# A table of values for each query block, in two or three chunks, with its own transposes and value products

## The diff under test

Each query block gets its own table of values, as wide as its band: 9 x 24 keys in chunks of 5 and 4 rows (120 and 96 keys) for the outer blocks, 9 x 32 keys in three chunks of 3 rows (96 keys) for the inner ones. That is 10 chunks a pair of heads in place of 6 that two blocks share. A value product covers one block, both parts: 2 x 64 = 128 columns. The padding of the probabilities goes; the upper partitions of the value tables are zeroed once instead. The load of the residual input moves to a later place in the queue.

```diff
-SPAN = 40
-SPAN_START = [BAND_START[0], BAND_START[2]]
-CHUNK_ROWS = 3
-CHUNKS = KEY_ROWS // CHUNK_ROWS
-CK = CHUNK_ROWS * SPAN
+CHUNK_ROWS = [[5, 4], [3, 3, 3], [3, 3, 3], [5, 4]]
+CHUNKS = [len(rows) for rows in CHUNK_ROWS]
+SLOT = [sum(CHUNKS[:j]) for j in range(BLOCKS + 1)]
+SLOTS, MAX_CHUNKS = SLOT[BLOCKS], max(CHUNKS)
+CK = max(rows[0] * w for rows, w in zip(CHUNK_ROWS, BAND))
+PART_ROWS = min(rows[1] * w for rows, w in zip(CHUNK_ROWS, BAND))
+def chunk_keys(j, g):
+    first = sum(CHUNK_ROWS[j][:g]) * BAND[j]
+    return slice(first, first + CHUNK_ROWS[j][g] * BAND[j])
...
-        pt = sb("pt", [P, CHUNKS, 2, 2, 2, OWN_ROWS * QB], F32R)
-        vs = sb("vs", [P, 2, CHUNKS, 2 * 2, HD], F32R)
+        pt = sb("pt", [P, 2, MAX_CHUNKS, 2, 2, OWN_ROWS * QB], F32R)
+        vs = sb("vs", [P, SLOTS, 2 * 2, HD], F32R)
...
-                v4 = v_d.rearrange("(g r t) d -> r t g d", g=CHUNKS, r=CHUNK_ROWS)
-                for j, start in enumerate(SPAN_START):
-                    for r in range(CHUNK_ROWS):
-                        src = v4[r, start:start + SPAN, :, i * P:(i + 1) * P]
-                        sp.dma_start(vb[SPAN * r:SPAN * r + SPAN, i % 2, j], src).then_inc(v_in[i % 2], 16)
+                v3 = v_d.rearrange("(r t) d -> r t d", t=GRID)
+                for j in range(BLOCKS):
+                    row = 0
+                    for g, rows in enumerate(CHUNK_ROWS[j]):
+                        src = v3[row:row + rows, BAND_START[j]:BAND_START[j] + BAND[j], i * P:(i + 1) * P]
+                        sp.dma_start(vb[0:rows * BAND[j], i % 2, SLOT[j] + g, :], src).then_inc(v_in[i % 2], 16)
+                        row += rows
...
-                if (name, i) == ("ZB", 1):
+                if (name, i) == ("YA", 2):
+                    sp.wait_ge(st_done, 3)
                     sp.dma_start(own_x, xo_d.rearrange("(t p) d -> p t d", p=P)).then_inc(own_in, 16)
...
+            nc.vector.memset(vb[PART_ROWS:P], 0.0).then_inc(pad_ok, 1)
...
             def turn(i, j):
                 claim(("T", i, j))
                 pe.wait_ge(p_ok, BLOCKS * i + j + 1)
-                for g in range(CHUNKS):
-                    mm = nc.tensor.transpose(bank_of(("T", i, j))[0:CK, g * P:(g + 1) * P], tt[:, j, g * CK:(g + 1) * CK], ident)
+                for g in range(CHUNKS[j]):
+                    keys = chunk_keys(j, g)
+                    mm = nc.tensor.transpose(bank_of(("T", i, j))[0:keys.stop - keys.start, g * P:(g + 1) * P], tt[:, j, keys],
+                                             ident)
...
-                for hd in range(2):
-                    for g in range(CHUNKS):
-                        mm = nc.tensor.matmul(bank_of(("O", i, j0))[:, hd * 2 * P:(hd + 1) * 2 * P],
-                                              vs[0:CK, j0 // 2, g, 2 * hd:2 * hd + 2, :].rearrange("p x d -> p (x d)"),
-                                              pt[0:CK, g, hd].rearrange("p s j q -> p (s j q)"), start=(g == 0),
-                                              stop=(g == CHUNKS - 1))
+                for j in (j0, j0 + 1):
+                    for hd in range(2):
+                        out = bank_of(("O", i, j0))[:, hd * 2 * P:(hd + 1) * 2 * P].rearrange("p (s j q) -> p s j q", s=2, j=2)
+                        for g in range(CHUNKS[j]):
+                            rows = chunk_keys(j, g).stop - chunk_keys(j, g).start
+                            mm = nc.tensor.matmul(out[:, :, j % 2, :],
+                                                  vs[0:rows, SLOT[j] + g, 2 * hd:2 * hd + 2, :].rearrange("p x d -> p (x d)"),
+                                                  pt[0:rows, j % 2, g, hd], start=(g == 0), stop=(g == CHUNKS[j] - 1))
```

More of the change, by code:

```diff
@@ L211, in build @@
         ws = sb("ws", [P, NS, 2, D], F32R)
-        pt = sb("pt", [P, CHUNKS, 2, 2, 2, OWN_ROWS * QB], F32R)
-        vs = sb("vs", [P, 2, CHUNKS, 2 * 2, HD], F32R)
-        vs_parts = vs[:].rearrange("p j g x d -> p (j g) x d")
-        vs_hi_part, vs_lo_part = vs_parts[0:CK, :, 0:4:3, :], vs_parts[0:CK, :, 1:3, :]
+        pt = sb("pt", [P, 2, MAX_CHUNKS, 2, 2, OWN_ROWS * QB], F32R)
+        vs = sb("vs", [P, SLOTS, 2 * 2, HD], F32R)
+        vs_hi_part, vs_lo_part = vs[0:CK, :, 0:4:3, :], vs[0:CK, :, 1:3, :]
         osum = sb("osum", [P, P])
         raw = sb("raw", [P, NS, D])
-        work = sb("work", [P, 21820])
+        work = sb("work", [P, 21336])
         at = [0]
@@ L252, in build @@
         osq, oms, ors = small[:, 32:36], small[:, 36:38], small[:, 38:40]
-        own_x = take(2 * D).rearrange("p (t d) -> p t d", t=2)
         fg = take(D)
@@ L291, in build @@
         t_at = at[0]
-        tt = take(BLOCKS * KEY_ROWS * SPAN).rearrange("p (j n) -> p j n", j=BLOCKS)
+        tt = take(BLOCKS * max(KEYS)).rearrange("p (j n) -> p j n", j=BLOCKS)
         vb_at = at[0]
-        vb = take(2 * 2 * CHUNKS * P).rearrange("p (b j g d) -> p b j g d", b=2, j=2, g=CHUNKS)
+        vb = take(2 * SLOTS * P).rearrange("p (b n d) -> p b n d", b=2, n=SLOTS)
         diag = work[:, vb_at:vb_at + TT * P]
@@ L301, in build @@
         dln = work[:, ln_at + (KT + 1) * OWN:ln_at + (KT + 2) * OWN]
+        own_x = work[:, ln_at:ln_at + 2 * D].rearrange("p (t d) -> p t d", t=2)
         res = work[:, k_at:k_at + 2 * D].rearrange("p (t d) -> p t d", t=2)
         sqj = work[:, c_at:c_at + CH]
-        assert ln_at + (KT + 2) * OWN <= bt_end and at[0] <= 21820
+        assert ln_at + (KT + 2) * OWN <= bt_end and at[0] <= 21336
         bank = {n: ctx.enter_context(nc.psum_tensor(n, [P, CH], F32))
@@ L369, in probs_of, with turned, turned_in @@
         def probs_of(j):
-            at_col = BAND_START[j] - SPAN_START[j // 2]
-            return tt[:, j, :].rearrange("p (r w) -> p r w", w=SPAN)[:, :, at_col:at_col + BAND[j]]
+            return tt[:, j, 0:KEYS[j]]
+        def turned(j, part):
+            return pt[0:chunk_keys(j, 0).stop, j % 2, 0:CHUNKS[j], :, part, :]
+        def turned_in(i, j):
+            return bank_of(("T", i, j))[0:chunk_keys(j, 0).stop, 0:CHUNKS[j] * P].rearrange("p (g h q) -> p g h q", h=2,
+                                                                                            g=CHUNKS[j])
         def table_of(tables, kd):
@@ L480, in _ @@
             sp.wait_ge(xn_ok, KT)
+            sp.wait_ge(pad_ok, 1)
             load_values(0)
@@ L526, in split_values_lo @@
                 pool.wait_ge(vs_hi, i + 1)
-                nc.gpsimd.tensor_tensor(vs_lo_part, vb[0:CK, i % 2].rearrange("p j g (h d) -> p (j g) h d", d=HD),
+                nc.gpsimd.tensor_tensor(vs_lo_part, vb[0:CK, i % 2].rearrange("p n (h d) -> p n h d", d=HD),
                                         vs_hi_part.bitcast(F32), ALU.subtract).then_inc(vs_lo, 1)
@@ L545, in _ @@
                 if p == 8:
[L547 to L550, removed]
                     biases(0)
@@ L653, in take_turned @@
                         act.wait_ge(pv_done, 2 * i + j0 // 2)
-                    nc.scalar.activation(pt[0:CK, :, :, 0, j % 2, :], bank_of(("T", i, j))[0:CK, 0:CHUNKS * P].rearrange(
-                        "p (g h q) -> p g h q", g=CHUNKS, h=2), ACT.Copy).then_inc(pt_hi, 1)
+                    nc.scalar.activation(turned(j, 0), turned_in(i, j), ACT.Copy).then_inc(pt_hi, 1)
             def split_values_hi(i):
-                act.wait_ge(v_in[i % 2], 16 * 2 * CHUNK_ROWS * (i // 2 + 1))
+                act.wait_ge(v_in[i % 2], 16 * SLOTS * (i // 2 + 1))
                 if i:
                     act.wait_ge(pv_done, 2 * i)
-                nc.scalar.activation(vs_hi_part, vb[0:CK, i % 2].rearrange("p j g (h d) -> p (j g) h d", d=HD),
+                nc.scalar.activation(vs_hi_part, vb[0:CK, i % 2].rearrange("p n (h d) -> p n h d", d=HD),
                                      ACT.Copy).then_inc(vs_hi, 1)
@@ L923, in scores @@
                 nc.vector.tensor_tensor_reduce(
-                    out=probs_of(j), in0=bank_of(("S", i, j))[:, 0:KEYS[j]].rearrange("p (r w) -> p r w", w=BAND[j]),
-                    in1=table_of(bt[i % 2], KIND[j]), scale=1.0,
+                    out=probs_of(j), in0=bank_of(("S", i, j))[:, 0:KEYS[j]],
+                    in1=bt[i % 2][:, KIND_AT[KIND[j]]:KIND_AT[KIND[j] + 1]], scale=1.0,
                     scalar=3e38, op0=ALU.add, op1=ALU.min, accum_out=mn[:, j:j + 1]).then_inc(bank_free(("S", i, j))[0], 1)
@@ L930, in take_turned_lo @@
                     dve.wait_ge(pt_hi, BLOCKS * i + j + 1)
-                    nc.vector.tensor_tensor(pt[0:CK, :, :, 1, j % 2, :], bank_of(("T", i, j))[0:CK, 0:CHUNKS * P].rearrange(
-                        "p (g h q) -> p g h q", g=CHUNKS, h=2), pt[0:CK, :, :, 0, j % 2, :].bitcast(F32), ALU.subtract).then_inc(
-                            bank_free(("T", i, j))[0], 1)
+                    nc.vector.tensor_tensor(turned(j, 1), turned_in(i, j), turned(j, 0).bitcast(F32), ALU.subtract).then_inc(
+                        bank_free(("T", i, j))[0], 1)
             def inverse(i, j):
@@ L1288, in turn @@
```

(8 more changed lines are left out.)

## What the kernel has to compute

```python
k_band = lax.dynamic_slice_in_dim(k, rs, kh, axis=1)[:, :, key_col]
v_band = lax.dynamic_slice_in_dim(v, rs, kh, axis=1)[:, :, key_col]
s = jnp.einsum('bjqhd,bijkhd->bjqhik', qb, k_band) * scale
s = jnp.where(valid_m, s + bias, NEG_INF)
p = jax.nn.softmax(s.reshape(s.shape[:4] + (kh * K_COL_BAND,)), axis=-1).reshape(s.shape)
o = jnp.einsum('bjqhik,bijkhd->bjqhd', p, v_band)
```

## Baseline

| | before |
|---|---|
| median of 3 runs | 397.2 us (396.77 to 397.23) |
| profiled execution: its own time, its span | 397.73 us, 395.9 us |
| TensorE products / weight loads busy | 382.4 us (97%) / 365.8 us (92%) |
| VectorE, ScalarE, GpSimd busy | 267.8, 227.1, 239.6 us |
| low part of the values (L527, GpSimd, 120x768), 8 times | 1,548 ns each |
| high part of the turned probabilities (L654, ScalarE, 120x384), 32 times | 485 ns each |
| low part of the same (L931, VectorE, 120x384), 32 times | 551 ns each |
| chain that ended last: TensorE | 85% |

### Profiler output for the unedited kernel

The page is one execution under the profiler, slowest core; times in us unless marked ns, Lnnn a source line. Parts: engine busy times, 40 slices in busy tenths (PEclk is TensorE's granted clock), DMA queues, the critical chain, the costliest instruction groups (busy, mean ns, idle before and its releaser), DMA issues.

```text
span 395.9 us, 7440 instructions; the slowest of 8 cores (391.8 to 395.9 us)
## 1 busy us (share of the span) xinstructions
PE 382.4 (97%) x2768; PEld 365.8 (92%) x2768; DVE 267.8 (68%) x649; ACT 227.1 (57%) x419; POOL 239.6 (61%) x138
## 2 busy tenths in 40 slices
PE   4999999999999999999999999999999999999993
PEld 4788888999999999999999999999999899999882
DVE  0694674887678957858767868677676476755662
ACT  3862565367458548557547647745745756854432
POOL 2248304567966876776776786786776447486301
PEclk9999999999999999999999999999999999999998
DMA  7966425647636535445535544635543343566502
GB/s 186 311 218 191 166 80 166 189 156 209 228 107 188 183 114 168 157 140 161 164 125 159 165 148 144 186 113 155 174 137 108 106 161 108 161 190 207 207 34 106
DMA packets 25283, 63.09 MB, mean 159 GB/s; under 512 B 2720, under 2 KB 9632, under 8 KB 25248
## 3 DMA queue, kind: packets, MB, share of 16 engines
q1 hardware_dynamic: 23504, 59.45, 47.7%
q10 hardware_dynamic: 1744, 3.18, 2.3%
HBM read 59.21 MB, written 3.41 MB: 158 GB/s over the span
## 4 chain that ended last, share of the span: by engine, by line
PE 85%; DVE 5%; ACT 4%; issue 3%; DMA 2%; POOLq 0%; POOL 0%; SPq 0%; DVEq 0%; ACTq 0%
PE pg L1188 60%; PE pg L1196 6%; PE pg L1241 5%; PE pO L1307 3%; PE pa L1292 3%; PE pa L1282 3%; DMA work<-ng 2%; PE pa L1241 1%; PE pC L1196 1%; PE pa L1196 1%; ACT ws L575 1%; DVE pC L873 1%; ACT pa L799 1%; DVE work L1147 0%; PE pa L1206 0%
## 5 line engine op out<-in xcount | busy, mean ns | idle before, releaser
L501 POOL TENSOR_TENSOR ws<-raw,ws 128x1024 fp32r<-128x1024 f32 x82 | 200.5, 2451 | 121.1 <-ACT ws L575 121.0
L1188 PE MATMUL pg<-h,ws 128*128 128x256 f32 (+2 forms) x1920 | 247.6, 288 | 0.6 <-DVE h L1111 0.6
L1188 PEld LDWEIGHTS pg<-h,ws 128*128 128x128 f32 x1920 | 242.7, 190 | 0.9 <-DVE h L1111 0.8
L575 ACT ACTIVATE ws<-raw 128x1024 fp32r<-128x1024 f32 x95 | 99.4, 1051 | 19.7 <-PE pa L1206 7.9
L873 DVE SCALAR_TENSOR_TENSOR pC<-work,pC 128x256 f32<-128x256 f32 x224 | 95.0, 483 | 0.7
L642 ACT ACTIVATE work<-work 128x216 f32<-128x216 f32 (+1 forms) x32 | 16.1, 504 | 18.6 <-DVE work L923 18.6
L1241 PE MATMUL pg<-ws,xg 128*128 128x512 f32 x72 | 22.2, 420 | 3.3 <-ACT xg L585 3.3
L834 DVE TENSOR_TENSOR ws<-raw,ws 128x1024 fp32r<-128x1024 f32 x13 | 17.2, 1323 | 8.6 <-ACT ws L575 8.5
L1196 PE MATMUL pg<-ws,h 128*128 128x512 f32 x96 | 21.9, 389 | 0.0
L1188 PE MATMUL pg<-xg,ws 128*128 128x256 f32 x168 | 21.5, 285 | 0.3 <-DVE xg L959 0.3
L1196 PEld LDWEIGHTS pg<-ws,h 128*128 128x128 f32 x96 | 18.0, 188 | 3.7
(11 more groups left out here) (149 smaller groups left out, 418.6 us busy)
## 6 DMA issues: line engine op xcount, KB each, us to landing
raw<-w SPq DMA_DIRECT2D x95, 512.0 KB, 4.0
work<-v_d SPq DMA_DIRECT2D x48, 60.0 KB
v_d<-work ACTq DMA_DIRECT2D x8, 256.0 KB, 2.2
work<-xt SPq DMA_DIRECT2D x7, 288.0 KB, 10.3
work<-et SPq DMA_DIRECT2D x8, 180.0 KB, 3.7
work<-xo SPq DMA_DIRECT2D x1, 1024.0 KB, 8.8
raw<-w SPq DMA_DIRECT2D x2, 256.0 KB, 7.0
work<-fg SPq DMA_DIRECT2D x1, 512.0 KB, 4.9
```

The costliest lines, as they stand in the source:

```text
L501: nc.gpsimd.tensor_tensor(ws[:, p % NS, 1, :], raw[:, p % NS, :], ws[:, p % NS, 0, :].bitcast(F32), ALU.subtract).then_inc(w_lo[p % NS], 1)
L575: nc.scalar.activation(ws[:, p % NS, 0, :], raw[:, p % NS, :], ACT.Copy).then_inc(w_hi, 1)
L1188: mm = nc.tensor.matmul(out, ws[:, p % NS, wpart, k * P:(k + 1) * P], src[:, k, xpart, cols], start=(k == 0 and xpart == 1), stop=(k == KT ...
```

## On the chip

The edit cost 2.1% of the run time.

The changed kernel took 405.05 us (median of 4 runs, 404.17 to 408.13) where the kernel before took 397.22: 7.8 us more, a ratio of 1.0212 with a 95% interval of 1.0179 to 1.0245. Run again on another chip it was 404.08 against 397.39, 1.0187 (1.0154 to 1.0221). In some executions one die's cores show a lower granted clock and the time is some per cent longer; the medians are over all executions, the ratios over those without this, so a ratio is not quite the quotient of its medians. The profiled execution took 405.06 us, its span is 403.3 us.

The account below looks back on a forecast made before the run. TensorE was taken to bound the changed stage: value products add 3.8 us over eight pairs, fewer transposes save 1.6, net about 2.2 us slower. Forecast 399.4 us, between 394.8 and 402.5.

Parts of the forecast that it names:

- What bounds the stage: Stage the change touches: TensorE bounds it, products back to back; other engines matter only if they make it wait.
- What a narrower product costs: Value products of 128 columns: the weight load sets the floor, 100 to 105 ns each, from one-column products about 100 apart.
- the strongest way to the other side: Value products: columns alone set the price, 78 ns, 20 cost 1.56 us, time 395.4 us; chance of faster 0.25.
- The size of that term: Value products per pair: 20 cost about 2.05 us where 12 cost 1.58, 0.47 us more, 3.8 us over eight pairs.
- my 0.19: Transposes on TensorE: 10 for 12 a pair, at 97 ns each, save 0.19 us a pair, 1.6 us over eight.
- The step that failed: Off TensorE's path: wider value split, smaller copies, ten value loads for six, late residual load; a few tenths at most.

## Review

### Why the prediction had the direction and missed the size

The change cost 7.8 us (397.22 to 405.05) where I forecast 2.2 (399.4) and gave 402.5 as the upper end. Two causes make up the 7.8: TensorE's value products, 4.7 us, and a wait in the first head pair for value loads that start late and take long, and for the weights queued behind them, 3.1 us on the slowest core. The first I had, too small; the second I had waved off.

**What bounds the stage.** I said TensorE, back to back, unless the other engines begin to make it wait. Right for pairs two to seven: nothing but its own instructions sets the step there, 31.36 us before and 31.95 after on every core. In the first pair they did make it wait.

**What a narrower product costs.** I said that a product of 128 columns cannot come faster than its 128x128 weights are loaded, and put the strongest way to the other side at 78 ns, the price by columns. That it is not priced by columns is shown: with the value products of the kernel before cut in two, each half as wide, a pair grew by 1.26 us for twelve more products, 105 ns each; and with the changed kernel's products narrowed from 128 to 64 columns the pair's step did not move (31.95). That the floor is the weight load is inferred: products of a single column came about 100 ns apart, and no run varied the width of the value products' weights. The Trainium skill, TensorE: Matmul & The Clock Gate, section "LDWEIGHTS (loading the stationary operand)", puts a load at the number of weight columns divided by 1.2, in ns: by estimate 107 ns for 128 columns. The trace agrees: ten products in 1.07 us. The Trainium skill, TensorE: Matmul & The Clock Gate, section "Back-to-back issue gap", gives about 81 ns for a sustained product of 128 columns; here it is 107, and that decides. I also said that the trace before held no product of 128 columns. It did: the transposes move 128 columns, with 120 columns of weights, and came 97 ns apart.

**The size of that term.** "20 products cost about 2.05 us where 12 cost 1.58" was too kind at both ends. The twelve cost 0.79 + 0.72 = 1.51 us: I had read one group of six, the dearer, and doubled it. The twenty cost 1.15 + 1.07 = 2.22: 107 ns a product and about 0.08 more in the group that follows the transposes. So 0.71 us a pair in place of 0.47. The transposes saved 0.23, close to my 0.19, and the projection products right behind the value products took 0.11 more, which I did not count. Net 0.59 measured on the pair's step, not 0.28: 4.7 us over eight pairs, not 2.2. That alone would have ended at 401.9, inside my range.

**The step that failed.** I gave all that is not TensorE's own work a few tenths at most: ten value loads for six were "off the path", and weight loads were to run ahead of use. The zeroing of the value tables I did not name. In the first pair the value loads cannot start before the last values are stored; then, on core 0, the sync queue took 7.47 us to issue ten of them where six had taken 2.29. ScalarE takes value splits, weight splits and gate functions in one order. It waited 4.54 us for the values, where it had not waited before, and the next weight piece, issued behind the loads 15.3 us after the end of the value projection and not 9.2, landed only as that split ended. So a gate function, VectorE's scores and TensorE came late, TensorE by 2.4 us in one wait. The zeroing had its part: it held VectorE for 2.19 us ahead of a weight split, which then took 2.24 us in place of 1.22, so the three weight pieces that wait for this split went out 3.4 us later, into the store of the values: that store took 5.1 to 5.9 us on five cores, and 4.2 to 4.4 on three with the zeroing put later. The first pair took 35.05 us on core 0, 3.1 more than the others, and the kernel's time is that of the slowest core.

How ScalarE's wait becomes TensorE's shows on the 40 cores of five runs (the changed kernel twice, the zeroing put later, the old shape of load, and both): where ScalarE waited up to 1.5 us for values and weight piece together, the first pair lost at most 0.1 us; where it waited longer, the pair lost that wait less 1.2 to 1.5 us.

That these causes make all of it was shown by taking them away. With the zeroing put later alone, up to 1.7 us of stall stayed; with the inner blocks' loads in the old shape alone (5.9 to 6.4 us of issue), up to 1.1 us; with both, none on any core (31.93 to 31.95), and the kernel stood 1.22% above before (0.82 to 1.63), which is the products' 4.7 us. The whole times of the first two, 1.31% and 1.35% above before, do not tell them apart; the steps do. With one weight piece put ahead of the loads, ScalarE waited for no piece and still 1.7 to 3.5 us for the values, and the first pair took 32.4 to 33.9 us. Why a load's issue takes 0.74 us in one shape and 0.38 in another was not settled: I expected loads by grid row to spread over more engines and be quick, and 36 of them took 17.09 us of issue and the kernel 451.18 us. Nor was it settled why cores that come late to the first pair mostly lose more in it.

**What was rightly left out.** The wider split of values on GpSimd (2,450 ns in place of 1,548, each pair) made nobody on TensorE's path wait, as the steady step of pairs two to seven shows. The residual's late load showed no cost either, though no run put it back alone: from the last value products to the end core 0 took 76.4 us, and 75.9 before, most of which is that the last group has ten products for six (0.35 us).

### What to carry to other kernels

Cutting products to skip padding pays only while the moving columns, not the weights, set the pace; count loads of weights, and take the price of all groups, not of one. Transfers count by the time until they have landed, their queue's issue time included, and a queue shared with weights passes that time on. Look at the one stage where they cannot start early, and at every core: a steady pipeline hides in its many rounds what its first round pays. Where a chain of waits names the transfer that landed last, look what else its reader waited for just before.

### What the runs showed of the hardware

- The issue time of a load on the sync queue depends on its shape more than on its bytes: 0.33 us for 128 rows of 4 KB (a weight piece); for 40 partitions of three 512 B pieces 0.38 on the even cores of the kernel before and 0.46 on the odd; 0.47 to 0.63 for 32 of three; 0.47 for 24 or 32 of one; about 0.74 for 96 or 120 partitions of one. No run tells what sets it.
- While the ten value loads are under way in the changed kernel (core 0, 72 to 82 us) the DMA engines move 61 GB/s; in the kernel before, which has weight pieces under way by then, the same ten microseconds have 223. ScalarE's waits show the values landed 3.7 to 6.0 us after their last issue on the eight cores of the changed kernel, and 2.0 us after it when loaded by grid row (core 3).
- The low split of 128x1024 on VectorE took 2.22 to 2.24 us in the changed kernel, behind the zeroing, and 1.22 to 1.23 before. In the first case GpSimd was in a split of its own (two from 61.06, 5.74 us on core 0); with the zeroing put later VectorE's came first and took 1.22 to 1.23 again, and GpSimd's two took 4.75 (core 0). The Trainium skill, SBUF — State Buffer, section "Who interferes with whom", has a VectorE instruction with two SBUF inputs contend with a GpSimd instruction that reads SBUF; the traces agree.
- TensorE's granted clock after a wait: with products of 64 columns, core 1, TensorE stood for 4.3 us, and its clock was 0.50 (the lower level, 1.2 GHz) from 89.8 to 92.0 us and 0.54 on average to 96.3; 24 projection products took 5.75 us. After the 2.4 us wait of the changed kernel, core 0, the clock stayed at 1.00 and 24 such products took 3.38 us.
